# The long convolution woven into the last in-projection tile, norm chunks spread over more up pairs, and a layer's first matmul groups run side by side

## What was changed

- The long convolution no longer runs by itself: its four quarters (4 weight blocks each) follow units 5, 6, 7 and 8 (counted from 0) of the layer's last in-projection tile. It uses PSUM banks 6 and 7 in turn instead of six banks, and four weight buffers instead of three; GpSimd clears them instead of VectorE. VectorE builds the first four blocks in two parts, behind units 3 and 4, the others behind units 5 to 7.
- The norm of the next layer is applied one chunk per up pair, behind pairs 2 to 9, instead of two behind pairs 2 to 5. Layer 1's woven units move to pairs 9 to 13 and 15 to 19. Stores and loads of x move with them.
- First tile of a layer: six out-projection groups take each chunk of `ac` in turn as it comes; the first two up pairs, and the first two units of layer 1's last in-projection tile, take each chunk of `h` in turn for four banks.

```diff
@@ -24,7 +24,7 @@
 SLOT = 2048
 NBLK = S // 32
 ROW = NBLK + 2
-NWB = 3
+NWB = 4
 PH = 32
 IN_ORDER = []
@@ -125,7 +125,9 @@
-A_AFTER = [6, 7, 8, 10, 11, 12, 14, 15, 16, 18]
+A_AFTER = [9, 10, 11, 12, 13, 15, 16, 17, 18, 19]
+CONV_AFTER = {3: (0, 2), 4: (2, 4), 5: (4, 8), 6: (8, 12), 7: (12, 16)}
 STREAM = _stream()
 UNIT = {name: q for q, name in enumerate(STREAM)}
@@ -241,7 +243,7 @@
         o += 3 * 2048
         ring = big[:, o:o + NSLOT * SLOT]
         tws = big[:, 0:8192].rearrange("p (m n) -> p m n", n=32)
-        wbd = [big[:, O_ACC + k * 2048:O_ACC + (k + 1) * 2048].rearrange("p (m n) -> p m n", n=128) for k in range(NWB)]
+        wbd = [big[:, 8192 + k * 2048:8192 + (k + 1) * 2048].rearrange("p (m n) -> p m n", n=128) for k in range(NWB)]
         resA = [big[:, 8192 + u * 2048:8192 + (u + 1) * 2048] for u in range(10)]
         tmp = [sb(f"tmp{k}", [128, T], F32) for k in range(4)]
         abuf = [sb(f"ab{k}", [128, T], BF16) for k in range(2)]
...
@@ -365,9 +368,10 @@
                 return s_dn, 8 * g + u // 2 + 1
-            sp.wait_ge(s_ain, 20 * NT)
             for q, (kind, l, i, u) in enumerate(STREAM):
-                if q >= NSLOT:
+                if q < NSLOT:
+                    sp.wait_ge(s_ain, 20 * (NT - 1) + 2 * min(q + 6, 10))
+                else:
                     sem, count = used_up(STREAM[q - NSLOT])
                     sp.wait_ge(sem, count)
                 if i == 0:
@@ -475,6 +479,11 @@
                         load_taps(0, k)
                 if i == 2:
                     load_taps(0, 3)
+                if i == NT - 1:
+                    for k in range(NWB):
+                        pool.wait_ge(s_ain, 20 * i + 2 * k + 2)
+                        nc.gpsimd.memset(wbd[k][:], 0.0).then_inc(s_wz, 1)
             for j in range(4):
                 short_gate(NT - 1, j)
@@ -535,10 +544,10 @@
                                                 op=ALU.add).then_inc(s_fix, 1)
                         if j > 0:
                             gated(p - 1, g)
-                        if i > 0 and j in ((1, 3) if l == 0 else (5, 7)):
-                            store_x(g - 1, 0 if j in (1, 5) else 1)
-                        if j in (10, 13) and i > 0 and g + 1 < L * NT:
-                            load_x(g + 1, (j - 10) // 3)
+                        if i > 0 and j in ((1, 3) if l == 0 else (6, 10)):
+                            store_x(g - 1, 0 if j in (1, 6) else 1)
+                        if j in ((11, 13) if l == 0 else (14, 16)) and i > 0 and g + 1 < L * NT:
+                            load_x(g + 1, 0 if j in (11, 14) else 1)
                         if i == 0 and 16 <= j <= 19:
                             ln_scale(g + 1, j - 16)
                         if l == 0 and i > 0:
...
@@ -634,9 +645,7 @@
                 b = ln_bank(g)
                 if i == 0:
-                    pe.wait_ge(s_t1, CHAIN["n1", NT * (l + 1) - 1] + 1)
-                    if l > 0:
-                        pe.wait_ge(s_t1, CHAIN["n2", g - 1] + 1)
+                    pe.wait_ge(s_bev, 32 * (l + 1))
                 else:
                     pe.wait_ge(s_r2, 8 * g)
                 if i > 1:
@@ -701,22 +710,24 @@
                                               start=c == 0, stop=c == NCH - 1)
                     mm.then_inc(s_ain, 1)
-            def long_conv(l):
-                pe.wait_ge(s_at, 4 * NT * (l + 1))
-                for b in range(16):
-                    j = b // 4
+            def long_conv(l, j):
+                pe.wait_ge(s_at, 4 * (NT * (l + 1) - 1) + j + 1)
+                if j == 0:
+                    pe.wait_ge(s_t1, CHAIN["n1", NT * (l + 1) - 1] + 1)
+                    if l > 0:
+                        pe.wait_ge(s_t1, CHAIN["n2", NT - 1] + 1)
+                for b in range(4 * j, 4 * j + 4):
                     pe.wait_ge(s_bw, 16 * l + b + 1)
                     for hf in range(2):
-                        bank = (2 * b + hf) % 6
                         n = 32 * l + 2 * b + hf
-                        if 2 * b + hf >= 6:
-                            pe.wait_ge(s_bev, n - 5)
-                        else:
-                            left(NT * (l + 1) - 1, (8, 9, 7)[bank // 2], bank % 2)
+                        if 2 * b + hf >= 2:
+                            pe.wait_ge(s_bev, n - 1)
                         for q in range(4):
                             c = b % 4 * 8 + hf * 4 + q
                             m = (hf * 4 + q) * 2
-                            out = ps[:, bank, q * 128:(q + 1) * 128]
+                            out = ps[:, 6 + hf, q * 128:(q + 1) * 128]
                             nc.tensor.matmul(out, lhsT=wbd[b % NWB][:, m, :], rhs=aT[:, j, c, 2:2 + NBLK], start=True, stop=False)
                             mm = nc.tensor.matmul(out, lhsT=wbd[b % NWB][:, m + 1, :], rhs=aT[:, j, c, 1:1 + NBLK],
                                                   start=False, stop=True)
@@ -741,25 +752,34 @@
                         mm.then_inc(s_out8, 1)
                 if i == 0:
-                    pe.wait_ge(s_bev, 32 * (l + 1))
                     for oc in range(6):
+                        left(NT * (l + 1) - 1, (8, 9, 7)[(4 + oc) % 6 // 2], oc % 2)
                         part(oc, 4, True, False)
                     pe.wait_ge(s_var, g + 1)
                     fill(7, 16)
-                for oc in range(NCH):
+                    W = [slot("O", l, 0, u)[:, 0:2048].rearrange("p (c n) -> p c n", c=NCH) for u in range(3)]
+                    for c in range(4):
+                        pe.wait_ge(s_y, 4 * g + c + 1)
+                        for oc in range(6):
+                            mm = nc.tensor.matmul(ps[:, (4 + oc) % 6, :], lhsT=W[oc // 2][:, c, oc % 2 * 128:oc % 2 * 128 + 128],
+                                                  rhs=ac[:, c, :], start=False, stop=c == 3)
+                            if c == 3:
+                                mm.then_inc(s_out8, 1)
+                for oc in range(6 if i == 0 else 0, NCH):
                     if oc >= 6:
                         pe.wait_ge(s_r2, 8 * g + oc - 5)
-                    elif i > 0 and oc < 2:
+                    elif oc < 2:
                         pe.wait_ge(s_ls, 4 * g + 4)
                         if l == 0 and i > 1:
                             pe.wait_ge(s_gb, 4 * (NT + i - 1))
-                    elif i > 0:
+                    else:
                         pe.wait_ge(s_tap, 4 * (NF * g - 2 + (oc - 2) // 2) + 3 + oc % 2)
-                    if i > 0 or oc >= 6:
-                        part(oc, 4, True, False)
+                    part(oc, 4, True, False)
                     part(oc, 0, False, True)
-                    if oc == (5 if i == 0 else 7):
+                    if oc == 7:
                         stat("n2", g, 0)
             def up_pair(g, j):
@@ -780,6 +800,36 @@
                         mm = nc.tensor.matmul(ps[:, j % 2 * 2 + s, :], lhsT=W[:, c, s * 128:(s + 1) * 128],
                                               rhs=h[1][:, c, :], start=c == 0, stop=c == NCH - 1)
                     mm.then_inc(s_up, 1)
+            def first_pairs(g):
+                l = g // NT
+                W = [slot("U", l, 0, j)[:, 0:2048].rearrange("p (c n) -> p c n", c=NCH) for j in range(2)]
+                pe.wait_ge(s_r2, 8 * g + 6)
+                for c in range(NCH):
+                    pe.wait_ge(s_h2, 8 * g + c + 1)
+                    for n in range(4):
+                        mm = nc.tensor.matmul(ps[:, n, :], lhsT=W[n // 2][:, c, n % 2 * 128:n % 2 * 128 + 128],
+                                              rhs=h[1][:, c, :], start=c == 0, stop=c == NCH - 1)
+                        if c == NCH - 1:
+                            mm.then_inc(s_up, 1)
+            def first_units(gA):
+                W = [slot("A", 1, NT - 1, u)[:, 0:2048].rearrange("p (c n) -> p c n", c=NCH) for u in range(2)]
+                pe.wait_ge(s_r1, 8 * NT)
+                for n in range(2):
+                    left(gA - 1, 9, n)
+                for c in range(NCH):
+                    pe.wait_ge(s_h1, 8 * gA + c + 1)
+                    for u in range(2):
+                        for n in (1, 0):
+                            mm = nc.tensor.matmul(ps[:, pair(gA, u) + n, :], lhsT=W[u][:, c, n * 128:(n + 1) * 128],
+                                                  rhs=h[0][:, c, :], start=c == 0, stop=c == NCH - 1)
+                            if c == NCH - 1:
+                                mm.then_inc(s_ain, 1)
             def down(g, oc):
                 l, i = g // NT, g % NT
@@ -815,12 +865,13 @@
             for i in range(NT):
                 for u in range(10):
                     inproj(i, u)
+                    if i == NT - 1 and 5 <= u <= 8:
+                        long_conv(0, u - 5)
                     if u == (3 if i > 0 else 4) and i + 1 < NT:
                         stat("n1", i + 1, 0)
```

(80 more changed lines are left out.)

## The computation

```python
def token_mixer(h, w_in, b_in, conv_a_w, conv_a_b, ln_a_g, ln_a_b, conv_b_w, w_out):
    u = jnp.einsum("bsd,de->bse", h, w_in) + b_in
    a_val, a_gate, g_b, g_c, v_sc = jnp.split(u, [512, 1024, 1536, 2048], axis=-1)
    a = a_val * jax.nn.sigmoid(a_gate)
    a = causal_dwconv(a, conv_a_w) + conv_a_b              # 31 taps
    a = jax.nn.silu(layernorm(a, ln_a_g, ln_a_b))
    s = g_b * causal_dwconv(g_c * v_sc, conv_b_w)          # 3 taps
    return jnp.einsum("bse,ed->bsd", jnp.concatenate([a, s], axis=-1), w_out)

def conv_ffn(h, w_up, conv_f_w, w_down):
    u = causal_dwconv(jnp.einsum("bsd,df->bsf", h, w_up), conv_f_w)   # 3 taps, d_ff 2816
    gate, val = jnp.split(u, 2, axis=-1)
    return jnp.einsum("bsf,fd->bsd", jax.nn.silu(gate) * val, w_down)

# x: (8, 4096, 1024) float32, 2 layers
for l in range(2):
    x = x + token_mixer(rmsnorm(x, mix_norm_g[l]), ...)
    x = x + conv_ffn(rmsnorm(x, ffn_norm_g[l]), ...)
return rmsnorm(x, final_norm_g)
```

## Baseline

| | |
|---|---|
| time, median of 3 | 2833.82 us (2832.82 to 2861.72) |
| profiled execution | 2834.14 us, its span on the slowest core 2833.1 us |
| cores | 2827.3 to 2833.1 us, granted clock 0.988 to 0.989 |
| busy: TensorE matmul | 2738.7 us (97%) |
| VectorE | 1997.4 us (71%) |
| ScalarE | 1367.2 us (48%) |
| GpSimd | 1163.5 us (41%) |

### Profiler output for the unedited kernel

How to read it: one execution, slowest core, us unless ns; L and a number is a source line. 1 busy time by engine, 2 the same in 40 slices (tenths; PEclk the granted TensorE clock), 3 DMA queues, 4 the chain that set the end, 5 groups by cost and what they waited for, 6 DMA issues and landing times.

```text
span 2833.1 us, 44849 instructions; the slowest of 8 cores (2827.3 to 2833.1 us)
## 1 busy us (share of the span) xinstructions
PE 2738.7 (97%) x12825; PEld 1240.8 (44%) x12825; DVE 1997.4 (71%) x2776; ACT 1367.2 (48%) x2747; POOL 1163.5 (41%) x1329
## 2 busy tenths in 40 slices
PE   7999889999999999999999997999999999999998
PEld 3444534444444444444444444444444444444443
DVE  5888767766758677676866636768686767777673
ACT  3555545544445444444544425545454545455352
POOL 2444125444253444435343301354444545444441
PEclk9999999999999999999999998999999999999999
DMA  7787466865757567574767671346464646555453
GB/s 168 141 144 147 95 150 166 229 199 179 217 152 220 167 204 197 167 227 149 217 177 215 195 225 65 120 143 213 149 204 154 197 153 198 183 173 190 165 193 112
DMA packets 141389, 492.81 MB, mean 174 GB/s; under 512 B 14848, under 2 KB 14976, under 8 KB 139648
## 3 DMA queue, kind: packets, MB, share of 16 engines
q1 hardware_dynamic: 120032, 375.64, 41.1%
q0 software_dynamic: 21120, 114.30, 19.1%
HBM read 509.81 MB, written 77.59 MB: 207 GB/s over the span
## 4 chain that ended last, share of the span: by engine, by line
PE 81%; DVE 9%; issue 6%; ACT 3%; DMA 1%; POOL 1%; DVEq 0%; SPq 0%; ACTq 0%; POOLq 0%
PE ps L780 34%; PE ps L799 21%; PE ps L700 17%; PE ps L738 8%; DVE big L1224 3%; DVE h L1108 2%; DVE xb L1108 1%; DVE big L1169 1%; ACT big L959 1%; DMA big<-wA 1%; ACT L892 1%; DMA xb<-xT 1%; DVE tmp L1140 0%; ACT L964 0%; DVE big L1157 0%
## 5 line engine op out<-in xcount | busy, mean ns | idle before, releaser
L780 PE MATMUL ps<-h,big 128*128 128x512 bf16 x5632 | 1247.2, 380 | 24.3 <-DVE big L1224 18.9
L1224 DVE SCALAR_TENSOR_TENSOR big<-ps,prm_sb,big 128x511 f32<-128x511 f32 (+1 forms) x1408 | 966.2, 745 | 255.4 <-ACT big L959 252.7
L780 PEld LDWEIGHTS ps<-h,big 128*128 128x128 bf16 x5632 | 547.9, 98 | 706.8 <-issue 59.5
L799 PE MATMUL ps<-big 128*128 128x512 bf16 x2816 | 615.6, 379 | 2.5 <-POOL big L492 2.5
L700 PE MATMUL ps<-h,big 128*128 128x512 bf16 x2560 | 575.4, 381 | 12.5 <-DVE h L1108 11.1
L534 POOL TENSOR_TENSOR big<-big,fx 128x4 f32<-128x4 f32 x352 | 118.6, 337 | 913.1 <-DVE big L1224 912.9
L959 ACT ACTIVATE big<-ps,prm_sb 128x512 f32<-128x512 f32 x704 | 477.8, 684 | 1.0
L492 POOL TENSOR_TENSOR big<-big 128x512 bf16<-128x512 f32 x352 | 460.9, 1311 | 16.6 <-ACT big L964 15.5
L799 PEld LDWEIGHTS ps<-big 128*128 128x128 bf16 x2816 | 275.3, 98 | 335.6 <-issue 4.0
L700 PEld LDWEIGHTS ps<-h,big 128*128 128x128 bf16 x2560 | 250.9, 98 | 324.3 <-issue 30.8
L888 ACT ACTIVATE sq<-xb 128x512 bf16<-128x512 f32 x320 | 194.0, 627 | 363.3 <-DVE xb L1210 227.2
(11 more groups left out here) (88 smaller groups left out, 1623.0 us busy)
## 6 DMA issues: line engine op xcount, KB each, us to landing
big<-sU SPq DMA_DIRECT2D x352, 512.0 KB, 4.7
big<-sD SPq DMA_DIRECT2D x256, 352.0 KB, 3.6
big<-sA SPq DMA_DIRECT2D x80, 512.0 KB, 6.6
big<-sO SPq DMA_DIRECT2D x64, 512.0 KB, 3.9
sU<-wU POOLq DMA_DIRECT2D x44, 512.0 KB, 10.5
xb<-xT SPq DMA_DIRECT2D x9, 2048.0 KB, 8.8
xM<-xb POOLq DMA_DIRECT2D x16, 1024.0 KB, 8.5
xb<-xM POOLq DMA_DIRECT2D x16, 1024.0 KB, 7.7
```

The costliest lines, as they stand in the source:

```text
L780: mm = nc.tensor.matmul(ps[:, j % 2 * 2 + s, :], lhsT=W[:, c, s * 128:(s + 1) * 128], rhs=h[1][:, c, :], start=c == 0, stop=c == NCH - 1)
L799: mm = nc.tensor.matmul(ps[:, oc % 4, :], lhsT=W[:, fc % 11 * 128:(fc % 11 + 1) * 128], rhs=gbuf[:, fc, :], start=fc == 0, stop=fc == NF - 1)
L1224: nc.vector.scalar_tensor_tensor(out=a[:, s, 2 - k:T], in0=ps[:, b + s, 0:T - 2 + k], scalar=pcol(l * PL + P_CFW + 6 * j + 3 * s + k), in1 ...
```

## Measured

The kernel now needs 0.66% less time.

| | before | changed |
|---|---|---|
| median of all runs | 2833.75 us | 2817.08 us |
| ratio | | 0.9934 (0.9921 to 0.9947) |
| profiled span, slowest core | 2833.1 us | 2813.2 us |
| mean granted clock of the cores | 0.988 to 0.989 | 0.992 to 0.994 |
| TensorE matmul busy | 2738.7 us | 2707.2 us (250 of 12825 matmuls missing from this core's trace) |

A forecast was written before the change was run, and what follows sets the result against it. TensorE is busy for 97% of the span, so only its gaps and slow-clock stretches can be won. 7 + 8 + 1 + 3 + 17 - 13 = 23 us saved, less about 2 for clock: 2813 us, 2792 to 2836.

The forecast's parts named there:

- the conv (weave, buffers, clearing, order of building): Last in-projection to out-projection: 32.7 us before, 29 us estimated with the woven two-bank conv; 3.7 saved per layer, 7 in all.
- out-projection of a layer's first tile side by side: Last four chunks no longer wait 4.4 us for ac with 20 matmuls after it: 4 us per layer, 8 in all.
- first two up pairs side by side: First up pairs of a layer gain about 0.5 us each, as pair 2 still waits for VectorE's taps; 1 us summed.
- first two units of layer 1's last in-projection side by side: Layer 1's first in-projection units, taken side by side, gain 3 us.
- norm chunks, woven units, stores and loads: Tap waits: 10 us saved in layer 1, 7 in layer 0; late last chunk idles seven layer 0 tiles: 13 lost.
- clock, behind new gaps: Slower TensorE clock behind new gaps takes about 2 us off the 23 us saved.

## Afterwards

### Why the time fell by 17 us and not by more

The forecast was 2813 us from seven terms; 2817 us were measured. The end was near, but that is partly luck: several terms missed and made up for each other.

| part | forecast, us saved | measured, us saved |
|---|---|---|
| the conv (weave, buffers, clearing, order of building) | 7 | 9 |
| out-projection of a layer's first tile side by side | 8 | 10 |
| first two up pairs side by side | 1 | 0 |
| first two units of layer 1's last in-projection side by side | 3 | 0.7 |
| norm chunks, woven units, stores and loads | 17 less 13 | 0 |
| clock, behind new gaps | -2 | in the lines above |

The measured parts add up to 20 us. So do the two profiled executions (2833.1 and 2813.2 us of span); the medians differ by 17.

**The main cause: six out-projection groups side by side, and a conv with short waits instead of long ones.** With the out-projection of a layer's first tile put back to one group after the other, the kernel took 2826.7 us, 10 us more than the changed kernel. The forecast had 8. It had counted the waits for the activations (4.4 us a layer before, 2.0 now) and the matmuls left behind the last of them. It had left out that those waits, with only one or four matmuls between them, are followed by a lower clock: 0.76 over 14 us with the groups put back, 1.00 in the changed kernel. 

The conv part was forecast at 7 us and is worth about 9: with nothing side by side, the stage from the last in-projection tile to the norm's mean is 2.9 us shorter than before in layer 0 and 6.4 us in layer 1. TensorE's waits in the conv, both layers, first before, then in the changed kernel:

```profile
PE ps L720 <- DVE big L1169: 14.5, 4, 4.0
```

```profile
PE ps L731 <- ACT aT L1025: 13.1, 22, 2.2
...
PE ps L731 <- DVE big L1227: 2.5, 2, 2.0
```

And the stretch from the conv to the out-projection, layers 0 and 1 before, then layer 0 of the changed kernel, with its last four units in it:

```profile
312.00:345.00 33.00, 22.82 (x267) 19.64 (x268) 28.58 (x74) 21.59 (x39) 3.41 (x4) 0.84 0.41 119
...
1709.00:1742.00 33.00, 23.18 (x269) 19.36 (x268) 29.19 (x74) 21.48 (x39) 3.08 (x3) 0.84 0.05 17
```

```profile
294.00:331.00 37.00, 29.32 (x311) 20.48 (x314) 29.12 (x78) 22.89 (x41) 2.27 (x2) 1.00 0.36 79
```

Before, TensorE stood four times for weight blocks, 3.1 to 4.0 us each, and the clock over the conv was 0.84. Now it waits as long in sum, but in 24 pieces, and the clock is 1.00 here; the other seven cores have one stretch of half clock in layer 0's conv, where each had two before. This is read from the traces. No run put back the building of the blocks, the number of buffers or the six banks alone, so which of them carries the gain is not shown.

Layer 1 gains more, and not by its clock before, which was the same 0.84. In the kernel with nothing side by side the first quarter of the conv held TensorE for 5.6 us in layer 1 and 8.7 us in layer 0, where TensorE and ScalarE wait for VectorE in it; the other quarters are alike.

**The weave itself gives nothing.** The forecast took a quarter at 6.3 us and four at 25. Measured were 7.9, 5.3, 5.3 and 6.0 us in layer 0, 24.5 in all: the sum was right, its parts were not. With the four quarters back to back behind the last unit the kernel took 2809.6 us, and the two conv stages were 0.7 and 1.9 us shorter than woven. A quarter holds TensorE until ScalarE has taken its groups, 1.45 us for two, wherever it stands. No matmul of the next unit is issued in those gaps, since they are in TensorE's order behind the quarter.

**The norm chunks: right in mechanism, and zero in sum.** With them, the woven units, the stores and the loads put back, the kernel took 2813.3 us, no slower than the changed one. The forecast had 17 us saved and 13 lost.
- Layer 1's tiles get shorter by 2.0 us each, 13.5 in all against 10 forecast: one chunk (0.74 us) and the taps (2.7 to 2.9 us) fit behind a pair of 3.45. The listed waits for taps fall from 11.8 to 2.8 us, which is less than the gain, because a listed wait begins at a matmul's modelled end: where 0.34 us are listed, the pairs stood 3.95 us apart instead of 3.45. Four pairs in seven tiles at 0.5 us make 14.
- In layer 0 the last chunk stands behind pair 9's taps and the first in-projection unit right behind pair 9 on TensorE. The idle was forecast at 2.5 us a tile; 2.3 us are listed, again from a modelled end. With that unit one pair later the wait is gone, tiles 2 to 6 are 2.4 us shorter each, and the kernel takes 2797.2 us. That one line is worth more than the whole change.
- Missed: the last tile of layer 0, 7.2 us longer, where the sum had under 1. Two things meet there. One is the wait for the last chunk, 2.3 us, behind which all eight cores ran at half clock for a while (0.91 over 20 us, some 1.8 us lost by an estimate from that row). The other is that unit 9's gates wait on ScalarE for GpSimd's product of unit 8, which is made one pair after unit 8. With units 8 and 9 in successive pairs ScalarE stands 6.34 us, though the matmuls for the first tap of pair 20 are done, and taps and gated products reach the down projection late, with a second stretch of half clock on seven cores:

```profile
1624.90 0.38 PE L849 MATMUL ps<-big 128*128 128x512 bf16 x1 [1.68 <-DVE big L1282]
```

In tiles 1 to 6 an out-projection lies between; in the last tile nothing does. With a pair between units 8 and 9 ScalarE's wait was 2.1 us and that tile 4.2 us shorter. The Trainium skill, page "PSUM — Partial Sum Buffer", section "Engine vs sequencer instructions", says that ScalarE's, VectorE's and GpSimd's queues are strictly first in, first out; the 6.34 us agree.

With unit 0 one pair later instead, the tile was 5.2 us shorter although ScalarE still stood 6.4 us; only 2.0 us over the kernel before were left. The two gains add up to more than the 7.2 us because both runs did away with the second stretch of half clock: with units 8 and 9 apart no core has it, with unit 0 later two cores do. Both at once were not tried.

**Side by side where the next wait is near: forecast small for the up pairs (1 us), too large for the in-projection units (3 us).** With the out-projection put back and these kept, the kernel took 2826.7 us; with all put back, 2826.4. The banks of the two up pairs all end together, their evictions and taps begin together, and pair 2 then waits 2.51 us for taps. In layer 1's last in-projection tile 0.7 us were gained, with the wait before it counted in. TensorE comes to the conv 5.2 us sooner, but its first quarter then waits 2.0 us for a weight block and 2.2 us for ScalarE, and takes 10.2 us instead of 5.6.

**The clock had the wrong sign in sum.** The forecast took off 2 us for slower clock behind new gaps. Such stretches did come in the woven tiles of layer 0, where the kernel before and the one with the norm chunks put back have none. But more went away around the conv and the out-projection: the mean granted clock rose, from 0.988 or 0.989 to 0.992 to 0.994. Against a span of 2813 us, 0.004 are at most some 11 us of full-speed work, an estimate. This is part of the stages above and not added to them.

### What to carry to other kernels

Where several accumulation groups wait for the same slowly arriving operands, taking each operand for all banks pays where the reader of the banks can follow (10 us here), and nothing where the next user of the banks then waits for all of them at once. Work woven between other work hides a wait only if something independent is in the engine's order within the gap, not behind it. When a producer is spread out to unburden an engine, move its consumer by as many places: eight chunks behind pairs 2 to 9 and the consumer behind pair 9 instead of 10 cost all that the spreading won.

### What the runs showed of the hardware that was not expected

Short idle stretches on TensorE cost more than their length. In the out-projection of a layer's first tile, waits of 1.27, 0.33, 2.15 and 0.64 us before one, one, one and 21 matmuls were followed by a clock of 0.76 over 14 us, and all eight cores had a stretch at half clock there. With waits of 1.3 and 0.48 us, and twelve matmuls behind each, it stayed at 1.00 on all eight. A single wait of 2.3 us behind dense work was followed by a half-clock stretch in 15 of 56 cases, and in the last tile on all eight cores.
